# A decoder layer with routed experts: token parts per token tile in the router, and another order at the router's and the program's end

## The chip, the core and the metric

The kernel runs on one core of one Trainium2 chip. The metric is the device time in microseconds (us) of one execution of the whole layer. TensorE, VectorE, ScalarE and GpSimd are called PE, DVE, ACT and POOL, as in the profile; SP issues most DMAs.

## What is computed

One decoder layer over 256 tokens of width 1024, in float32: a combined input projection, a state space branch and an attention branch with gates, an output projection with a residual sum, then a mixture of experts and a gate on a per-layer embedding. The change touches only what follows the residual sum:

```python
# x: (256, 1024) after the attention and state space part
t = rms_norm(x, ffn_norm_g)
logits_grp = t @ w_rg + b_rg;  grp = argmax(logits_grp)          # 4 groups
logits_exp = einsum('td,nde->tne', t, w_re) + b_re                # 8 experts in each group
top_vals, top_idx = top_k(logits_exp[grp], 2)
w = softmax(top_vals) * softmax(logits_grp)[grp]
x = x + sum over e in top_idx of  w_e * (silu(t @ w_g[grp, e]) * (t @ w_u[grp, e])) @ w_d[grp, e]
x = x + sigmoid(rms_norm(x, ple_norm_g) @ w_ple_gate) * (p @ w_ple)
```

## The kernel before, in words

**Numbers in two parts.** Every matmul operand is kept as a high part (a copy by ACT that rounds) and a low part (the rest, by DVE). `split_hi` (L538, 128x2048) and `split_lo` (L855) make them of each 1 MB weight piece; `mm3` (L1412 to L1414) multiplies hi by hi, hi by lo and lo by hi. Pieces come through a ring of eight raw buffers; ACT and DVE run three pieces ahead of PE (`AHEAD`), and a piece's DMA is issued by SP once the piece eight before it is used (`piece_used`).

**The router** starts when DVE has added the output projection to the residual in `x1` (two token tiles of 128 tokens). PE transposes `x1`, multiplies one half of the embedding (`embedding(1)`), the router's logits (L1732) and the other half (`embedding(0)`). ACT takes two transposed banks, squares `x1` for the norm (`square_sums`, L547), rounds all of `x1` into `xnh` (L774, written by chunk of channels), empties the embedding's first bank to `pp` (L777), takes a first exponential (L779), waits for DVE's second sum (`lg_in`, 2), takes the second exponential (L781), and only then empties the other embedding bank (L784). DVE computes the logits, the group maximum and its one-hot (`grp_done`), then the whole low part `xnl` (L894), then reads the ranks of the tokens in their groups, which PE summed from the one-hot (`rank_pe`, L1740 to L1744). From the ranks come the slot and group columns `slotc` and `ohc`, the `plan` (how many blocks there are), ten tables `pma` of 128x128 (one-hot matrices of token against slot, five for each token tile, L1300), two more for the first block (`pm`), and a chain of small operations down to the experts' weights `wl8`.

**The gather** sorts the tokens into slots by matmul, chunk of 128 channels by chunk (L1756): eight matmuls for each of eight chunks, over both token tiles, both parts and two halves of the 640 slots. The chunks alternate between two pairs of PSUM banks. ACT empties the even chunks (L792), DVE the odd ones (L1340), each times the norm's gain. Chunk 0 waits for the whole of `xnh`, `xnl` and `pma`; chunk 1 for `pj_read[G_PLE % 2]`, the embedding copy at L784, which used its banks. Then ACT rounds the first block's tokens in two halves (`tokens_hi`, L789), DVE takes the rest (`tokens_lo`), and PE loads the number of blocks and starts the loop.

**The loop** has four blocks here, one for each group; each has 24 pieces in the order of `MOE`. After the last piece of a block, ACT and DVE make the high and low part of the block's output (`yh` L829, `yl`), which PE multiplies by the transposed one-hot of the tokens (`scatter`, L1779 and L1780), and DVE adds to `x1` (`tokens_added`). Within a block the scatter of the previous one comes after the second piece. After the last block it comes at once, for both token tiles.

**The end.** Once both token tiles are added, PE transposes `x1` (L1467), ACT and DVE make the two parts `ah`, `al` (L567, L882), and PE multiplies them by the gate's weights, four pieces, 22.7 us. Each of four quarters (128 tokens by 512 channels) then goes through a sigmoid on ACT (L842), a product with `pp` and a sum with `x1` on DVE, and a DMA to the output.

What sets the order around the change is the order in which each engine's instructions are written, since every engine works through its own list, and semaphores between the engines.

## Time and profile before

| | us |
|---|---|
| median of 3 timed executions | 652.3 |
| lowest and highest of them | 647.13, 652.65 |
| the profiled execution, its own time | 647.91 |
| its span, from the first to the last instruction | 645.9 |
| busy in the span: PE, DVE, ACT, POOL | 598.4, 514.6, 427.0, 36.8 |
| mean granted TensorE clock, as a share of full speed | 0.981 |

The times below are us from the start of the span of the profiled execution. An engine's busy time doesn't count waits. The chain of waits is the work that ended last, followed back from the end.

### The profile page before, as it was taken

Reading aid. Unit: us, or ns where it says so; the run is one execution under the profiler, and the core shown is the slowest. Engines: PE = TensorE matmul, PEld = TensorE weight load, DVE = VectorE, ACT = ScalarE, POOL = GpSimd, SP = SyncE. Lnnn points to the kernel's source line nnn. Section 1 sums busy time; section 2 is a strip of 40 time slices with the busy share of each in tenths; the row PEclk is TensorE's granted clock in tenths of the full one; section 3 lists DMA queues with packets and bytes.
Section 4 is the critical chain, followed back from the end, with each engine's and each line's share of the span. In section 5 each row is a group of like instructions: output and inputs, shape, how many; then the busy total and the mean of one; then the engine's idle time right before and its main releaser. Section 6 shows DMA issues by size and latency. Waiting matters only on the chain.

```text
span 645.9 us, 10031 instructions
## 1 busy us (share of the span) xinstructions
PE 598.4 (93%) x3559; PEld 508.7 (79%) x3559; DVE 514.6 (80%) x756; ACT 427.0 (66%) x632; POOL 36.8 (6%) x64
## 2 busy tenths in 40 slices
PE   3999999899799899995899999999999999999787
PEld 2988878789799799774788877888778877888565
DVE  4999845876887666668499989999899989999752
ACT  6469775755877944371577778777877778777541
POOL 6002202000011100020000000000000000000000
PEclk9999998899999999996899999999999999999999
DMA  9985423232334346532099999999999998999101
GB/s 239 316 306 180 131 84 113 66 125 90 113 131 131 131 155 245 189 130 66 21 316 363 357 370 333 328 348 373 352 301 355 370 375 319 327 366 340 67 0 66
DMA packets 55285, 145.13 MB, mean 225 GB/s; under 512 B 10033, under 2 KB 10386, under 8 KB 55250
## 3 DMA queue, kind: packets, MB, share of 16 engines
q1 hardware_dynamic: 54906, 144.49, 64.5%
q0 software_dynamic: 288, 0.17, 0.4%
q8 instruction: 21, 0.34, 0.2%
q14 instruction: 14, 0.11, 0.1%
q10 hardware_dynamic: 56, 0.01, 0.0%
HBM read 143.60 MB, written 1.05 MB: 224 GB/s over the span
## 4 chain that ended last, share of the span: by engine, by line
PE 78%; DVE 10%; ACT 6%; issue 4%; DMA 1%; SPq 1%; POOL 0%; ACTq 0%; DVEq 0%
PE pj L1412 18%; PE pj L1414 17%; PE pj L1413 17%; PE sc L1412 4%; PE sc L1414 4%; PE sc L1413 4%; PE pj L1756 2%; DVE wlo L855 1%; ACT whi L538 1%; PE ov L1575 1%; PE tp L1802 1%; PE sc L1556 1%; PE sc L1547 1%; DVE tt L894 1%; PE sc L1538 1%
## 5 line engine op out<-in xcount | busy, mean ns | idle before, releaser
L855 DVE TENSOR_TENSOR wlo<-raw,whi 128x2048 fp32r<-128x2048 f32 x134 | 304.9, 2287 | 32.1 <-ACT whi L538 31.9
L538 ACT ACTIVATE whi<-raw 128x2048 fp32r<-128x2048 f32 x134 | 256.4, 1917 | 46.1 <-PE pj L1414 25.5
L1412 PE MATMUL pj<-whi,hgh 128*128 128x512 f32 x256 | 104.0, 406 | 0.0
L1414 PE MATMUL pj<-whi,hgl 128*128 128x512 f32 x256 | 101.9, 398 | 0.0
L1413 PE MATMUL pj<-wlo,hgh 128*128 128x512 f32 x256 | 101.6, 397 | 0.0
L1412 PE MATMUL pj<-whi,ah 128*128 128x512 f32 x160 | 65.3, 408 | 1.5 <-DVE al L882 1.5
L1413 PE MATMUL pj<-wlo,ah 128*128 128x512 f32 x160 | 63.6, 397 | 0.0
L1414 PE MATMUL pj<-whi,al 128*128 128x512 f32 x160 | 63.5, 397 | 0.0
L1414 PEld LDWEIGHTS pj<-whi,hgl 128*128 128x128 f32 x256 | 48.6, 190 | 11.5
L1412 PEld LDWEIGHTS pj<-whi,hgh 128*128 128x128 f32 x256 | 48.9, 191 | 10.5 <-DVE hgl L894 0.5
L1413 PEld LDWEIGHTS pj<-wlo,hgh 128*128 128x128 f32 x256 | 48.6, 190 | 10.1
L1412 PE MATMUL sc<-whi,ach 128*128 128x512 f32 x128 | 51.0, 398 | 1.9 <-DVE acl L894 1.9
L1414 PE MATMUL sc<-whi,acl 128*128 128x512 f32 x128 | 50.5, 395 | 0.0
L1413 PE MATMUL sc<-wlo,ach 128*128 128x512 f32 x128 | 50.5, 394 | 0.0
L1412 PE MATMUL pj<-ah,whi 128*128 128x256 f32 x160 | 48.0, 300 | 2.4 <-DVE al L882 2.4
L1413 PE MATMUL pj<-al,whi 128*128 128x256 f32 x160 | 46.4, 290 | 0.0
L1414 PE MATMUL pj<-ah,wlo 128*128 128x256 f32 x160 | 46.3, 290 | 0.0
L1412 PEld LDWEIGHTS pj<-whi,ah 128*128 128x128 f32 x160 | 30.6, 191 | 8.8 <-issue 2.4
L1414 PEld LDWEIGHTS pj<-whi,al 128*128 128x128 f32 x160 | 30.4, 190 | 7.2
L1413 PEld LDWEIGHTS pj<-wlo,ah 128*128 128x128 f32 x160 | 30.5, 191 | 6.4
L1412 PEld LDWEIGHTS pj<-ah,whi 128*128 128x128 f32 x160 | 31.6, 198 | 3.3 <-issue 3.3
L803 ACT ACTIVATE ach<-tp 128x256 fp32r<-128x256 f32 x32 | 12.4, 386 | 32.0 <-PE tp L1802 32.0
(312 smaller groups left out, 1032.9 us busy)
## 6 DMA issues: line engine op xcount, KB each, us to landing
raw<-in_w_exp_gate_dram SPq DMA_DIRECT2D x64, 512.0 KB, 4.5
raw<-in_w_exp_up_dram SPq DMA_DIRECT2D x64, 512.0 KB, 5.9
raw<-in_w_exp_down_dram SPq DMA_DIRECT2D x64, 512.0 KB, 5.2
raw<-in_w_in_dram SPq DMA_DIRECT2D x44, 512.0 KB, 5.0
raw<-in_w_attn_up_dram SPq DMA_DIRECT2D x8, 512.0 KB, 4.4
raw<-in_w_out_dram SPq DMA_DIRECT2D x8, 512.0 KB, 4.7
raw<-in_w_ple_gate_dram SPq DMA_DIRECT2D x8, 512.0 KB, 6.4
raw<-in_w_ssm_up_dram SPq DMA_DIRECT2D x4, 512.0 KB, 4.4
```

The costliest lines, as they stand in the source:

```text
L538: e.activation(whi[:, i % NSPL, :], raw[:, i % NRAW, :], ACT.Copy).then_inc(hi_done, 1)
L803: e.activation(ach[:, x % 2], tp[:, 0:FF].rearrange("p (r n) -> p r n", r=2), ACT.Copy).then_inc(m_ach, 1)
L855: w.tensor_tensor(wlo[:, i % NRAW, :], raw[:, i % NRAW, :], whi[:, i % NSPL, :].bitcast(F32), ALU.subtract).then_inc(lo_done, 1)
L894: return w.tensor_tensor(o, x, z, op)
L1412: m.matmul(o, lh, rh, start=start, stop=False, skip_group_check=True)
L1413: m.matmul(o, lh, rl, start=False, stop=False, skip_group_check=True)
L1414: return m.matmul(o, ll, rh, start=False, stop=stop, skip_group_check=True)
L1538: ins = m.transpose(sc[:, r, P * jj:P * jj + P], ex[:, r, jj, :], ident[:])
L1547: ins = m.matmul(sc[:, 1, c0:c0 + NCH], bt[:, r, jj, :], u4[:, k, jj, :], start=True, stop=True)
L1556: ins = m.matmul(sc[32 * i:32 * i + 32, 0, P * jj + 32 * i:P * jj + P], ex[:, r, jj, P - 32:], cz[:, r, jj, 0:CH - i, :].rearrange("p n h ...
L1575: ins = m.matmul(ov[:, c0 + 1:c0 + NCH], cz[:, r, jj, 1:, :].rearrange("p n h -> p (n h)"), rs[:, k % 2, x0:x0 + NCH - 1], start=False, st ...
L1756: ins = m.matmul(gather_bank(c)[:, q], by_chunk(part)[:, t, c], pma[:, t, SLOTS // 2 * q:SLOTS // 2 * q + SLOTS // 2], start=(t == 0 and p ...
```

## The change

The kernel after has the token parts made one token tile at a time: ACT rounds tile 0 before the squares and tile 1 behind them; DVE takes the low part of tile 0 ahead of the logits and of tile 1 between the two halves of the tables. The tables `pma` come ahead of the plan, and PE waits for each token tile's table and parts by itself in chunk 0. ACT empties the second embedding bank before the second exponential, and all eight chunks of the gather; the first half of the first block's tokens is rounded behind chunk 5. In the loop the low part of the last split of a block (`split_lo` of piece 23 + 3) comes behind the two `yl`. At the end PE transposes each token tile when it has been added, and the last quarter of the output goes out in two parts of 256 channels (`OUTS`).

```diff
@@ -92,6 +92,7 @@
 MOE = moe_order()
+OUTS = ((0, 0, 0, 512), (0, 1, 0, 512), (1, 0, 512, 1024), (1, 1, 512, 768), (1, 1, 768, 1024))
 class Steps:
@@ -318,7 +319,7 @@
         m_gat = sem("m_gat")
-        hg_act, hg_dve = sem("hg_act"), sem("hg_dve")
+        hg_act = sem("hg_act")
         hg_end = sem("hg_end")
@@ -342,6 +343,11 @@
             return pj[:, 1 - c % 2, :].rearrange("p (q s) -> p q s", q=2)[:, :, 0:SLOTS // 2]
+
+        def gate_of(i, t, c0, c1):
+
+            k = 4 * i + 2 * t + (c0 - 512 * i) // S
+            return f8[:, k:k + (c1 - c0) // S].rearrange("p c s -> p (c s)")
         def full(eng, G):
@@ -452,13 +458,11 @@
                 load(N_PRE + j, plain(ple[j]), nb)
-            for i in range(2):
-                for t in range(T):
-
-                    sp.wait_ge(o_ready, T * i + t + 1)
-                    c = slice(512 * i, 512 * i + 512)
-                    sp.dma_start(outd[:, t, c], x1[:, t, c]).then_inc(o_out, 16)
-            sp.wait_ge(o_out, 2 * T * 16)
+            for n, (i, t, c0, c1) in enumerate(OUTS):
+
+                sp.wait_ge(o_ready, n + 1)
+                sp.dma_start(outd[:, t, c0:c1], x1[:, t, c0:c1]).then_inc(o_out, 16)
+            sp.wait_ge(o_out, len(OUTS) * 16)
         @block.gpsimd
@@ -766,35 +770,44 @@
             act.wait_ge(pj_read[1], read_count(G_WO + 1))
+            def xn_hi(t):
+
+                e.activation(by_chunk(xnh)[:, t], x1[:, t, :].rearrange("p (j c) -> p c j", c=KC), ACT.Copy)\
+                    .then_inc(xnh_done, 1)
             for k in (2, 3):
...
                     .then_inc(f8_done, 1)
+            xn_hi(0)
             square_sums((yh[:], yl[:]), x1, 2, xsq)
-            e.activation(by_chunk(xnh), x1[:].rearrange("p t (j c) -> p t c j", c=KC), ACT.Copy).then_inc(xnh_done, 1)
+            xn_hi(1)
             act.wait_ge(ple_pe, 1)
...
             e.activation(rt[:, :, 48:52], rt[:, :, 44:48], ACT.Exp).then_inc(lg_exp, 1)
+            full(act, G_PLE)
+            e.activation(pp[:, 0, :], pj[:, G_PLE % 2, :], ACT.Copy).then_inc(pj_read[G_PLE % 2], 1)
             act.wait_ge(lg_in, 2)
             e.activation(rt[:, :, 90:91], rt[:, :, 89:90], ACT.Exp).then_inc(lg_exp, 1)
-            full(act, G_PLE)
-            e.activation(pp[:, 0, :], pj[:, G_PLE % 2, :], ACT.Copy).then_inc(pj_read[G_PLE % 2], 1)
+            def half_hi(h, b):
+                c = slice(KC // 2 * h, KC // 2 * h + KC // 2)
+                e.activation(hgh[:, c], block_tokens(h, b), ACT.Copy).then_inc(m_hgh, 1)
             def tokens_hi(b):
                 for h in range(2):
-                    c = slice(KC // 2 * h, KC // 2 * h + KC // 2)
-                    e.activation(hgh[:, c], block_tokens(h, b), ACT.Copy).then_inc(m_hgh, 1)
-            for c in range(0, KC, 2):
+                    half_hi(h, b)
+            for c in range(KC):
                 act.wait_ge(m_gat, c + 1)
...
                              scale=gains[:, 1, c:c + 1]).then_inc(hg_act, 1)
-            act.wait_ge(hg_act, KC // 2)
-            act.wait_ge(hg_dve, KC // 2)
+                if c == 5:
+                    act.wait_ge(hg_act, 4)
+                    half_hi(0, 0)
+            act.wait_ge(hg_act, KC)
             act.wait_ge(hg_end, 1)
-            tokens_hi(0)
+            half_hi(1, 0)
             act.wait_ge(plan_done, 1)
@@ -835,13 +848,11 @@
             act.wait_ge(xrs, 3)
-            for i in range(2):
-                for t in range(T):
-                    act.wait_ge(gate_pe, T * i + t + 1)
-
-                    e.activation(f8[:, 4 * i + 2 * t:4 * i + 2 * t + 2].rearrange("p c s -> p (c s)"),
-                                 pj[:, i, 512 * t:512 * t + 512], ACT.Sigmoid, scale=nrm[:, 4 + t:5 + t])\
-                        .then_inc(pl_sig, 1)
+            for i, t, c0, c1 in OUTS:
+                act.wait_ge(gate_pe, T * i + t + 1)
+
+                e.activation(gate_of(i, t, c0, c1), pj[:, i, 512 * t + c0 - 512 * i:512 * t + c1 - 512 * i],
+                             ACT.Sigmoid, scale=nrm[:, 4 + t:5 + t]).then_inc(pl_sig, 1)
         @block.vector
@@ -1236,6 +1247,12 @@
                         .then_inc(wr_done, 1)
+            def xn_lo(t):
+
+                dve.wait_ge(xnh_done, t + 1)
+                tt_(by_chunk(xnl)[:, t], x1[:, t, :].rearrange("p (j c) -> p c j", c=KC),
+                    by_chunk(xnh)[:, t].bitcast(F32), ALU.subtract).then_inc(xnl_done, 1)
+            xn_lo(0)
             dve.wait_ge(lg_pe, 1)
@@ -1262,9 +1279,6 @@
             dve.wait_ge(grp_done, 1)
-            dve.wait_ge(xnh_done, 1)
-            tt_(by_chunk(xnl), x1[:].rearrange("p t (j c) -> p t c j", c=KC), by_chunk(xnh).bitcast(F32),
-                ALU.subtract).then_inc(xnl_done, 1)
             dve.wait_ge(rank_pe, 1)
@@ -1275,7 +1289,14 @@
             st.add(w.tensor_scalar(slotc[:, :, NG:NG + 1], R(95, 96), -float(P), None, ALU.add))
-            st.add(w.tensor_scalar(ohc[:, :, NG:NG + 1], R(95, 96), float(P), None, ALU.is_ge))
+            st.do(w.tensor_scalar(ohc[:, :, NG:NG + 1], R(95, 96), float(P), None, ALU.is_ge))
+            for t in range(T):
+                for n in range(NG + 1):
+                    ins = w.tensor_scalar(pma[:, t, P * n:P * n + P], iota[:], slotc[:, t, n:n + 1],
+                                          ohc[:, t, n:n + 1], ALU.is_equal, ALU.mult)
+                ins.then_inc(pm_all, 1)
+                if t == 0:
+                    xn_lo(1)
             st.add(w.reduce_sum(cnt[:, 4:5], cnt[:, 0:4], AX))
@@ -1290,16 +1311,14 @@
                 ins.then_inc(m_pm, 1)
+            def half_lo(h, base, b):
+                dve.wait_ge(m_hgh, base + (h + 1))
+                c = slice(KC // 2 * h, KC // 2 * h + KC // 2)
+                tt_(hgl[:, c], block_tokens(h, b), hgh[:, c].bitcast(F32), ALU.subtract).then_inc(m_hgl, 1)
+
             def tokens_lo(base, b):
                 for h in range(2):
-                    dve.wait_ge(m_hgh, base + (h + 1))
-                    c = slice(KC // 2 * h, KC // 2 * h + KC // 2)
-                    tt_(hgl[:, c], block_tokens(h, b), hgh[:, c].bitcast(F32), ALU.subtract).then_inc(m_hgl, 1)
-            for t in range(T):
-                for n in range(NG + 1):
-                    ins = w.tensor_scalar(pma[:, t, P * n:P * n + P], iota[:], slotc[:, t, n:n + 1],
-                                          ohc[:, t, n:n + 1], ALU.is_equal, ALU.mult)
-            ins.then_inc(pm_all, 1)
+                    half_lo(h, base, b)
             one_hot(0)
@@ -1335,13 +1354,9 @@
             ins.then_inc(wl_done, 1)
-            for c in range(1, KC, 2):
-                dve.wait_ge(m_gat, c + 1)
-                w.tensor_scalar(hga[:, c, 0:SLOTS].rearrange("p (q s) -> p q s", q=2), gather_bank(c),
-                                gains[:, 1, c:c + 1], None, ALU.mult).then_inc(hg_dve, 1)
-            dve.wait_ge(hg_dve, KC // 2)
+            half_lo(0, 0, 0)
             dve.wait_ge(hg_end, 1)
-            tokens_lo(0, 0)
+            half_lo(1, 0, 0)
             nb = dve.value_load(plan[0:1, 0:1], min_val=NG, max_val=NG + 1)
@@ -1363,7 +1378,7 @@
                     last = kind == "g" and h == 1 and x == NE - 1
-                    if not last:
+                    if not last and i < PER_BLOCK - 1:
                         split_lo(N_PRE + i + AHEAD, b)
@@ -1388,19 +1403,19 @@
                         ALU.subtract).then_inc(m_yl, 1)
+                split_lo(N_PRE + PER_BLOCK - 1 + AHEAD, b)
             for t in range(T):
...
             split_lo(N_PRE + 3, nb)
-            for i in range(2):
-                for t in range(T):
-                    dve.wait_ge(pl_sig, T * i + t + 1)
-                    sgm = f8[:, 4 * i + 2 * t:4 * i + 2 * t + 2].rearrange("p c s -> p (c s)")
-                    st.do(tt_(sgm, sgm, pp[:, t, 512 * i:512 * i + 512], ALU.mult))
-                    xs = x1[:, t, 512 * i:512 * i + 512]
-                    tt_(xs, xs, sgm, ALU.add).then_inc(o_ready, 1)
+            for n, (i, t, c0, c1) in enumerate(OUTS):
+                dve.wait_ge(pl_sig, n + 1)
+                sgm = gate_of(i, t, c0, c1)
+                st.do(tt_(sgm, sgm, pp[:, t, c0:c1], ALU.mult))
+                xs = x1[:, t, c0:c1]
+                tt_(xs, xs, sgm, ALU.add).then_inc(o_ready, 1)
         @block.tensor
@@ -1749,24 +1764,25 @@
                     if c >= 2:
-                        pe.wait_ge((hg_act, hg_dve)[c % 2], c // 2)
+                        pe.wait_ge(hg_act, c - 1)
                     for t in range(T):
+                        if c == 0:
+                            pe.wait_ge(pm_all, t + 1)
+                            pe.wait_ge(xnh_done, t + 1)
                         for part in (xnh, xnl):
+                            if c == 0 and part is xnl:
+                                pe.wait_ge(xnl_done, t + 1)
                             for q in range(2):
...
                     ins.then_inc(m_gat, 1)
-            pe.wait_ge(xnh_done, 1)
-            pe.wait_ge(xnl_done, 1)
-            pe.wait_ge(pm_all, 1)
             pe.wait_ge(pj_read[(G_PLE + 1) % 2], read_count(G_PLE + 1))
...
             pe.wait_ge(m_pm, 1)
-            pe.wait_ge(hg_act, KC // 2)
-            pe.wait_ge(hg_dve, KC // 2)
+            pe.wait_ge(hg_act, KC)
             nb = pe.value_load(plan[0:1, 0:1], min_val=NG, max_val=NG + 1)
@@ -1847,8 +1863,13 @@
                 scatter(t, t, nb * 2)
-            pe.wait_ge(m_add, (nb + 1) * T)
-            transposes(x1, xt_banks, xt3)
+            for t in range(T):
+                pe.wait_ge(m_add, nb * T + (t + 1))
+                for k, bank in enumerate(xt_banks):
+                    for q in range(2):
+                        ins = m.transpose(bank[:, q * S + t * P:q * S + t * P + P], x1[:, t, 2 * k + q::KC], ident[:])
+                    if t == T - 1:
+                        ins.then_inc(xt3, 1)
             for j in range(4):
```

## Rows read from the trace of the kernel before

**Rows 1.** The chain of waits around the gather: start us, us, what.

```profile
290.66 3.88 DVE xnl L894
...
303.08 10.25 PE pj L1756 x56
```

**Rows 2.** Stretches around the gather: bounds, us, busy, PEclk, DMA share, GB/s.

```profile
292.60:298.60 6.00, 0.02 (x1) 0.00 (x0) 5.86 (x24) 0.00 (x0) 0.00 (x0) 0.82 0.53 174
298.60:303.10 4.50, 2.49 (x9) 2.12 (x9) 3.64 (x22) 1.19 (x3) 0.00 (x0) 0.50 0.01 4
303.10:306.70 3.60, 3.60 (x14) 3.60 (x14) 2.23 (x9) 0.62 (x1) 0.00 (x0) 0.50 0.00 0
306.70:313.30 6.60, 6.60 (x44) 6.22 (x43) 1.77 (x2) 2.39 (x3) 0.00 (x0) 1.00 0.00 0
...
316.90:320.30 3.40, 3.40 (x10) 2.62 (x9) 1.57 (x1) 1.80 (x1) 0.00 (x0) 0.50 0.01 2
```

**Rows 3.** Timeline of PE and DVE in the router: start us, us, what.

```profile
288.83 0.42 DVE L1249 SCALAR_TENSOR_TENSOR rt<-ov,nrm,wrb 128x36 f32<-128x36 f32 x2 [4.08 <-PE ov L1732]
...
292.25 0.36 PE L1744 MATMUL ov<-rt,ones 128*128 128x4 f32 x2
...
295.13 0.16 DVE L1278 TENSOR_SCALAR ohc<-rt 128x2 f32<-128x2 f32 x1
...
295.79 2.65 DVE L1300 TENSOR_SCALAR pma<-iota,slotc,ohc 128x128 fp32r<-128x128 f32 x10
...
298.87 0.21 DVE L894 TENSOR_TENSOR rt<-rt 128x64 f32<-128x64 f32 x1
```

**Rows 4.** Timeline of ACT in the router.

```profile
285.28 3.97 ACT L774 ACTIVATE xnh<-x 128x2048 fp32r<-128x2048 f32 x1
...
301.92 0.21 ACT L781 ACTIVATE rt<-rt 128x2 f32<-128x2 f32 x1 [10.22 <-DVE rt L894]
...
307.35 0.80 ACT L792 ACTIVATE hga<-pj,gains 128x640 f32<-128x640 f32 x1 [3.63 <-PE pj L1756]
```

**Rows 5.** Timeline of DVE after an inner block, then after the last.

```profile
393.63 2.29 DVE L855 TENSOR_TENSOR wlo<-raw,whi 128x2048 fp32r<-128x2048 f32 x1 [0.22 <-ACT whi L538]
...
607.29 2.29 DVE L855 TENSOR_TENSOR wlo<-raw,whi 128x2048 fp32r<-128x2048 f32 x1
609.49 1.28 DVE L894 TENSOR_TENSOR yl<-sc,yh 128x512 fp32r<-128x512 f32 x2
...
613.88 1.22 DVE L894 TENSOR_TENSOR x<-x,pj 128x1024 f32<-128x1024 f32 x1 [0.49 <-PE pj L1780]
```

**Rows 6.** Timeline of ACT and PE after the last block.

```profile
607.10 0.60 ACT L829 ACTIVATE yh<-sc 128x512 fp32r<-128x512 f32 x1 [0.38 <-PE sc L1414]
...
610.23 0.62 PE L1779 MATMUL pj<-yh,pT 128*128 128x512 f32 x1 [3.17 <-DVE yl L894]
...
615.96 1.57 ACT L567 ACTIVATE ah<-sc,gains 128x256 fp32r<-128x256 f32 x4 [8.27 <-PE sc L1467]
```

**Rows 7.** Stretches at the end of the loop, with the columns of rows 2.

```profile
610.20:613.90 3.70, 3.61 (x8) 2.22 (x8) 1.81 (x3) 0.00 (x0) 0.00 (x0) 0.54 0.00 0
613.90:618.60 4.70, 2.03 (x16) 1.84 (x16) 2.96 (x6) 2.64 (x8) 0.00 (x0) 1.00 0.00 0
```

**Rows 8.** The chain of waits: the first matmul of the gate.

```profile
618.65 0.47 PE pj L1412
```

**Rows 9.** DVE by form: line, what, count, busy us, mean ns, idle before.

```profile
L894 DVE TENSOR_TENSOR ac<-a,pj 128x256 f32<-128x256 f32 x32 | 13.5, 421 | 1.1
...
L894 DVE TENSOR_TENSOR f<-f,pp 128x512 f32<-128x512 f32 x4 | 2.8, 693 | 14.6 <-ACT f L842 14.6
```

**Rows 10.** DMA issues: what, count, KB each, us from issue to landing.

```profile
out_dram<-x SPq DMA_DIRECT2D x4, 256.0 KB, 2.0
```

**Rows 11.** Timeline of POOL and DVE while the router's first operations run.

```profile
289.53 0.41 POOL L524 CAST pT<-mask 128x256 fp32r<-128x256 f32 x1
...
289.71 0.32 DVE L894 TENSOR_TENSOR rt<-rt 128x8 f32<-128x8 f32 x2
```

## The prediction

> **What bounds the kernel now.** I read the page first (busy times and the granted clock in 40 slices), then the chain of waits, then stretches of time around the two places that the change touches, and last the timelines there. PE is busy for 598.4 of the 645.9 us, and the chain of waits is PE's for most of its length. So an edit is worth only what it lets PE start earlier, or what it changes in PE's clock. Two places have a gap. At the router PE has nothing from 292.6 to 298.7 and works 2.49 us in the next 4.5 us, at a granted clock of 0.50, its lower level of 1.2 GHz; the higher, 2.4 GHz, comes back at about 306.7, after 3.6 us of unbroken work [rows 2]. The chain runs there through DVE's whole low part (3.88 us), the tables, the embedding copy, and then the gather, 10.25 us for its last seven chunks [rows 1]. At the end of the loop PE waits 3.17 us for DVE's `yl` [rows 6], does the scatter at a clock of 0.54 and then has 2.03 us of work in 4.7 us [rows 7]. The reader is to see in both that a gap costs twice: the wait, and work at half the clock behind it. A third place, the start of the first block, has 3.4 us at 0.50 too [rows 2].
>
> **Router, up to the tables.** ACT's instructions ahead of the first exponential are the same in sum; the rounding of 3.97 us [rows 4] is cut in two of about 2.0, and the squares come between them, so the norm is known 2.0 us later. The squares end at 285.3, where the rounding starts [rows 4]; POOL adds 1.1, so the norm is there at 286.4 and will be at 288.4, and DVE is let go at 288.83 by PE's logits [rows 3]: no cost, with 0.4 us to spare; without the logits in front it would be paid in full. DVE does the low part of tile 0, 1.95 us, in the 4.08 us that it waits for the logits [rows 3], hidden there. PE's ranks end at 292.25 + 0.36 = 292.6 [rows 3], but DVE reads them only behind the low part, 290.66 + 3.88 = 294.5 [rows 1]. With that gone DVE is there at 292.65, 1.85 us earlier. From there to `ohc` it is 0.8 us (294.46, where the low part's successor starts, to 295.13 + 0.16) and a wait of 0.03: the first table starts at 293.5. Ten tables take 2.65 us [rows 3], five 1.35: tile 0 is ready at 294.9. Then the low part of tile 1, 1.95 us, and five tables again: ready at 298.1. The plan (0.6 us) and `pm` (0.5) come behind, so the chain of small operations starts at 299.1, not 298.87 [rows 3]. In sum: half of chunk 0 can run at 294.9, the other half at 298.1 rather than 298.7 with the first half still to do. Chunk 0 is done at about 299.2, where it was done at 300.8.
>
> **The gather.** The copy at L784 no longer waits behind the second exponential, so chunk 1 follows at once and is done by 301.4; before, it began at 303.08 [rows 1]. But ACT works through its list in order, and the second exponential still stands ahead of its first eviction. That exponential came at 301.92 after 10.22 us of waiting for DVE [rows 4]; it comes at 302.15 now, for DVE's small operations start 0.25 later. The first eviction runs until 302.4 + 0.80 = 303.2, and chunk 2, which needs its banks, starts at 303.25. So one chunk of eight is gained, less 0.2 us. From 303.08 to ACT's eviction at 307.35 [rows 4] PE did two chunks, 3.6 us of it at half the clock; the other five took the remaining 6.0 us, 1.2 each, so at half the clock one is about 2.2. If the clock comes back 3.6 us into the burst as before, chunk 2 ends at 305.45, chunk 3 at 307.3 and chunk 7 at 312.1, where it was 313.3 [rows 1]: **-1.2 us**. The bounds: at full clock throughout, 303.25 + 6 x 1.2 = 310.45, -2.9; at half throughout 303.25 + 6 x 2.2 = 316.45, +3.1. I take the value with the clock as the trace has it. ACT alone can keep up: 0.80 us for a chunk of 1.2; behind chunk 5 it has 0.62 us more, which leaves chunk 7's eviction at most 0.1 late. From the last eviction to the first block all is as before, except that half of the tokens is already rounded; PE didn't wait for that half long, so 0.
>
> **Start of the first block.** It comes as soon after the gather as before, with the same gap. The stretch at half clock, 3.4 us [rows 2], cost about 1.7. It may come or not: between 0 and -1.7, and the same gap had it here, so I take **0**.
>
> **Inner block ends, three of them.** DVE does `yl` at once and the 2.29 us split behind it. Its list is as long as before, and it waited 0.22 us for ACT behind both [rows 5]; PE needs that split only with the third piece, and scatters behind the second. I take **0**, between -0.2 and +0.3 each: the end would be the loop's own instructions, if the split no longer covers them.
>
> **After the last block.** The second `yh` ends at 607.70 [rows 6]. DVE's split from 607.29 to 609.5 stood ahead of `yl` [rows 5]; now `yl` runs from 607.3 to 607.95 and to 608.6, and the scatter starts at 608.0, not 610.23: the gap is 1 us, so the clock should hold and eight matmuls take 1.9 us, not 3.65. But DVE now has the split in front of the sums: it runs until 610.8, and the two sums end at 612.0 and 613.1, where they ended at 613.88 + 1.22 = 615.1 [rows 5]. PE does tile 0's transposes in between, so that ACT starts on the first bank some 0.55 us behind the last sum rather than 0.86 (615.96 [rows 6] less 615.1). The gate's first matmul comes 2.2 to 2.3 us earlier than 618.65 [rows 8]; I take 2.2. Against it: from 609.9 to 616.4 PE has only its 16 transposes, 2.0 us, in 6.5 us. In the trace 2.03 us in 4.7 left the clock up [rows 7], 2.49 in 4.5 us behind an idle 6.0 were at half [rows 2]. The new stretch is the longer and looks more like the second. If the clock is down for 3.6 us of the gate, as in each of the other bursts, that costs half of it, 1.8. So **-0.4 us**, between -2.2 (clock up) and +0.4 (down for 5.2 us).
>
> **Output.** The last quarter in two parts: DVE has four operations of 0.42 for two of 0.69 [rows 9], +0.3; ACT's first part is 0.27 shorter by the same proportion; the last DMA has 128 KB rather than 256. It took 2.0 us to land [rows 10]; at the 330 GB/s that 174 GB/s at a share of 0.53 come to [rows 2], 128 KB are 0.4. Together **-0.35**, between +0.3 and -1.0 (half of the landing saved). I take -0.3.
>
> **Sum.** -1.2 + 0 + 0 - 0.4 - 0.3 = -1.9 us. The profiled execution took 647.9, its span is 645.9 with 2.0 around it, so 646.0 for one like it. The median of the runs shown is 652.3, and 647.13, 652.30 and 652.65 lie in two groups 5 us apart; the profiled one belongs to the lower, and nothing in its trace tells what the upper has more. I go by the median: 652.3 - 1.9 = 650.4.
>
> **The rivals.** (a) The clock stays up where I have it down: in the gather from chunk 2 (-2.9), in the first block (-1.7) and in the gate (-2.2), with -0.3: -7.1, 645.2. For it: shorter gaps all over, and the gather's work now begins in two pieces from 294.9 on. Against it: the longest quiet stretch of each place is still there. All three together get 0.14, one or two of them (648.0 on the middle) 0.24. The Trainium skill (TensorE: Matmul & The Clock Gate, "What's actually happening") says that the check behind the clock runs freely and doesn't start with the kernel. By that rule the same kernel would have each of these stretches in some executions and not in others, and the spread of the runs would stay; the one trace here can't show it.
> (b) DVE and POOL get in each other's way. POOL's norm is 2.0 us later, and so are its copies (0.41 for 256 columns [rows 11], 0.6 for 512) and lie on DVE's first small operations. If each of four such operations waits for a copy of 0.6, the ranks come 2.4 us later, less 0.6 of slack (PE is busy with the embedding until 291.2): +1.8, and the second exponential with them; -0.1 in all, 652.2. Against it: a pair of DVE operations at 289.71 ran in 0.32 us while POOL's copy ran from 289.53 [rows 11]. Chance 0.07. The Trainium skill (SBUF — State Buffer, "SBUF: two separate sides") has such a lock between a GpSimd operation and a VectorE one with two operands in SBUF, where the later waits for the whole of the other; that pair of rows speaks against its biting here.
> (c) The gather doesn't gain, since PE's first chunks only move a wait: chunk 2 starts with ACT's first eviction, and if DVE's chain is 1 us later than I have it, by the low part and the tables, the -1.2 is gone: -0.7, 651.6. Chance 0.12.
> (d) Slower: the gather's work is cut into pieces (294.9, 298.1, 303.25), and the clock stays at half through all of chunks 2 to 7. That is +3.1, and -0.7 for the rest: +2.4, 654.7. It decides from the third chunk at half clock on, for each adds 1.0 to a gain of 1.2 that already has one and a half in it. Against it: the clock came back after 3.6 us of unbroken work [rows 2]. Chance 0.04.
>
> **Numbers.** My forecast, -1.9 give or take 1.2, gets 0.39; (a) 0.38 in its two forms, (b) 0.07, (c) 0.12, (d) 0.04. The range: 643.5 (the lower group of runs with -4) to 653.2 (the upper with +0.5 to +1). More than 1% from before, which is about what a measurement of this kernel can tell from no change, is 6.5 us: all of (a), or a median of after that falls in the lower group of runs, together 0.26. Slower by over 1% needs more than (d): 0.03. Within 1%: 0.71.
>
> **What would show it.** Right: the copy at L784's successor ahead of the second exponential; a wait of ACT for DVE in front of the first `hga`; chunk 2 at 0.1 to 0.3 us behind 303; the scatter 2.2 us earlier at the full clock; DVE's sums straight behind a split; a granted clock of 0.5 at the start of the gate. Wrong: a clock of 1.0 in the gather's chunks or in the gate's first 3 us (then (a)); DVE's small operations further apart than 0.2 us next to POOL's copies (then (b)); PE waiting at an inner block's end.

## The result, and the profile after

| | before | after |
|---|---|---|
| median of 20 runs each, us | 647.41 (644.02 to 652.65) | 643.99 (642.50 to 648.81) |
| ratio, 95% interval | | 0.9945 (0.993 to 0.9961) |
| profiled execution / its span, us | 647.9 / 645.9 | 644.6 / 642.7 |

The kernel after is faster by 3.6 us, between 2.5 and 4.5. The forecast was -1.9, outside of that interval. The time itself, 643.99, lies 6.4 us under the 650.4 predicted and just inside the range: 4.9 of the 6.4 are the base, since the three runs shown had a median of 652.3 and twenty have 647.4.

First the chain of waits of after, around the gather:

```profile
293.82 1.37 DVE pma L1295 x5
295.19 1.96 DVE xnl L905
297.15 1.28 DVE pma L1295 x5
...
302.48 0.21 ACT rt L792
302.69 0.69 ACT hga L803
303.43 9.00 PE pj L1776 x48
312.45 0.80 ACT hga L803
```

The tables and the low part of tile 1 stand where [rows 1] had the whole low part. The second exponential is at 302.48 (302.15 expected), chunk 2 at 303.43 (303.25), and six chunks are left behind it where [rows 1] had seven at 303.08. The stretches with the bounds and columns of [rows 2], then of the end:

```profile
292.60:298.60 6.00, 1.17 (x8) 0.85 (x7) 5.53 (x21) 0.45 (x1) 0.00 (x0) 0.86 0.53 175
298.60:303.10 4.50, 3.45 (x12) 3.05 (x12) 3.71 (x22) 0.62 (x2) 0.00 (x0) 0.50 0.01 4
303.10:306.70 3.60, 3.27 (x12) 3.28 (x13) 1.81 (x11) 1.69 (x3) 0.00 (x0) 0.50 0.00 0
306.70:313.30 6.60, 5.71 (x38) 5.45 (x36) 0.69 (x1) 4.47 (x8) 0.00 (x0) 0.96 0.00 0
...
316.90:320.30 3.40, 3.40 (x16) 2.78 (x15) 2.74 (x3) 2.51 (x2) 0.00 (x0) 1.00 0.32 94
...
613.80:617.40 3.60, 3.57 (x9) 2.82 (x10) 2.84 (x5) 3.60 (x6) 0.00 (x0) 0.50 0.00 0
617.40:638.20 20.80, 20.80 (x89) 16.52 (x87) 5.06 (x7) 2.72 (x5) 0.92 (x2) 0.99 0.07 26
```

The clock is at its lower level, 1.2 GHz, until about 307 in the gather, as before. In the first block (316.9 to 320.3) it is 1.00 where [rows 2] has 0.50, with 16 matmuls for 10. And the half clock is now in the gate, whose first 3.6 us hold 9 matmuls.

DVE and PE behind the last block, from the timeline of after:

```profile
604.77 1.28 DVE L905 TENSOR_TENSOR yl<-sc,yh 128x512 fp32r<-128x512 f32 x2
605.97 2.28 DVE L866 TENSOR_TENSOR wlo<-raw,whi 128x2048 fp32r<-128x2048 f32 x1
608.16 2.35 DVE L905 TENSOR_TENSOR x<-x,pj 128x1024 f32<-128x1024 f32 x2
```

```profile
605.50 0.50 PE L1795 MATMUL pj<-yh,pT 128*128 128x512 f32 x1 [0.94 <-DVE yl L905]
...
609.43 0.71 PE L1870 MATMUL sc<-ident,x 128*128 128x128 f32 x4 [1.68 <-DVE x L905]
...
610.57 0.86 PE L1870 MATMUL sc<-ident,x 128*128 128x128 f32 x4
...
613.83 0.76 PE L1427 MATMUL pj<-whi,ah 128*128 128x512 f32 x1 [1.55 <-DVE al L893]
```

`yl` comes at once and the scatter waits 0.94 us instead of 3.17 [rows 6]; both sums stand straight behind the split; the transposes come tile by tile, and the gate's first matmul takes 0.76 us where 0.47 stood [rows 8].

For comparisons that don't hang on one execution, the trace was cut at five events: the end of the residual sum (t0), the first block's first matmul, the first scatter of the last block, the gate's first matmul, the start of the last quarter's sigmoid (of its first part, where it goes out in two). In us:

| profile | t0 | router and gather | loop | scatter to gate | gate | output |
|---|---|---|---|---|---|---|
| before, 3 profiles | 280.4, 281.2, 282.5 | 35.56 | 293.80 | 8.04 | 22.62 | 4.54 |
| after, 4 profiles | 280.6, 279.1, 279.0, 279.0 | 34.31 | 290.53 | 8.35 | 24.43 | 4.48 |
| difference | | -1.25 | -3.27 | +0.31 | +1.81 | -0.06 |

These sum to -2.5 us behind t0. The rest, up to -3.6, is not explained: it lies ahead of t0, where the change touches nothing, or in half-clock stretches that came oftener or more seldom in the twenty runs than in these few profiles. The 8.04 of before is such a mean: the scatter's eight matmuls ran at half the clock in two of its profiles (8.42 and 8.46 us to the gate) and at the full clock in the third (7.25). All times of single profiles below are lengths of these stages.

### The profile page after: what moved, and what is told of

It reads as the page before. It is cut to its first block, busy times and chain, and to the rows that moved or that the text cites. A ratio compares the mean times of both kernels' runs of the same rounds, so it can differ in the third digit from the quotient of the medians.

```text
span 642.7 us, 10036 instructions
## 1 busy us (share of the span) xinstructions
PE 598.4 (93%) x3559; PEld 508.8 (79%) x3559; DVE 512.1 (80%) x755; ACT 430.4 (67%) x638; POOL 36.6 (6%) x64
## 4 chain that ended last, share of the span: by engine, by line
PE 78%; DVE 9%; ACT 6%; issue 4%; DMA 1%; SPq 1%; POOL 0%; ACTq 0%; DVEq 0%
PE pj L1427 18%; PE pj L1429 18%; PE pj L1428 18%; PE sc L1427 4%; PE sc L1429 4%; PE sc L1428 4%; DVE wlo L866 2%; ACT whi L542 1%; PE pj L1776 1%; PE ov L1590 1%; PE tp L1818 1%; PE sc L1571 1%; PE sc L1562 1%; DVE tt L905 1%; PE sc L1553 1%
```

## The experiments

Each run was compared with the kernel before on the same chip; the ratio has its 95% interval, and 0.001 of it is 0.65 us.

**The parts alone.** Does the router gain by the parts per tile and the tables, or by the one line that frees the bank? And is the end really worth 0.4?

`copy_alone`: the kernel before with one move.

```diff
             e.activation(rt[:, :, 48:52], rt[:, :, 44:48], ACT.Exp).then_inc(lg_exp, 1)
+            full(act, G_PLE)
+            e.activation(pp[:, 0, :], pj[:, G_PLE % 2, :], ACT.Copy).then_inc(pj_read[G_PLE % 2], 1)
             act.wait_ge(lg_in, 2)
             e.activation(rt[:, :, 90:91], rt[:, :, 89:90], ACT.Exp).then_inc(lg_exp, 1)
-            full(act, G_PLE)
-            e.activation(pp[:, 0, :], pj[:, G_PLE % 2, :], ACT.Copy).then_inc(pj_read[G_PLE % 2], 1)
```

> The kernel before, with one edit: ACT copies the second embedding bank ahead of the second exponential instead of behind it. Theory (order of ACT's list): chunk 1 of the gather then follows chunk 0 at about 300.8 instead of 303.1, chunk 2 waits for ACT's first eviction, which still stands behind the exponential, and starts at about 303.2 to 303.4. So this one line gives nearly all that the whole router part gives: the gather's end 1.0 to 1.9 us earlier, -1.2 us in time. Rival (the tables): the gain comes from the token parts per tile and the tables ahead of the plan, and this edit alone gives under 0.3 us, since ACT's chunk 0 and DVE's chunk 1 are late anyway. DVE empties chunk 1 here only behind its chain of small operations (304.6), so chunk 3 may wait some tenths more than in the kernel after.

Measured: 644.11, ratio 0.9944 (0.9911 to 0.9976): some 3.6 us where 1.2 were expected, in an interval from 1.6 to 5.8. Router and gather take 33.86 us, 1.7 less than before's mean and no more than the whole change's 34.31. Chunk 3 has to wait for DVE's copy of bank 1, which starts only when DVE's list has come to it:

```profile
303.36 0.37 DVE L1335 SCALAR_TENSOR_TENSOR wl<-rt,wl 128x8 f32<-128x8 f32 x2
303.64 0.88 DVE L1340 TENSOR_SCALAR hga<-pj,gains 128x640 f32<-128x640 f32 x1
```

```profile
304.58 0.56 PE L1756 MATMUL pj<-pma,xnh 128*128 128x320 f32 x2 [0.97 <-DVE hga L1340]
```

That wait is 0.97 us, and the gather still ends as early as after's. The clock helps it here: it is back at 302.2, and in after's profile only at 307.2. But `sums_first` and `transposes_together` (below) have after's router and the clock back as early behind t0 as here, and their router and gather take 34.17. So in the router the token parts, the tables and the eviction by ACT alone bring nothing that these profiles show beyond the one line. How much of its 1.7 us is the earlier clock, they don't separate.

`yl_first_alone`: the kernel before with the order of the last split.

```diff
-                    if not last:
+                    if not last and i < PER_BLOCK - 1:
                         split_lo(N_PRE + i + AHEAD, b)
...
                         ALU.subtract).then_inc(m_yl, 1)
+                split_lo(N_PRE + PER_BLOCK - 1 + AHEAD, b)
```

> The kernel before, with one edit: the low part of a block's last split comes behind the two yl. Theory: the scatter after the last block starts 2.2 us earlier at the full clock, DVE's sums end 2.0 us earlier, the gate starts about 1.9 us earlier, and of this the clock takes back 1.8 when the granted clock falls to 0.5 in the gate's first 3.6 us: -0.1 to -0.5 us in time, -2 in an execution in which the clock stays up. Inner block ends: no change (under 0.1 us each). Rival (the inner ends): the split is late for the third piece of each next block and PE waits at three inner ends: slower by 0.3 us or more.

Measured: 645.61, 0.9969 (0.994 to 0.9997): -2.0, between -0.2 and -3.9, so the expected -0.1 to -0.5 is not excluded by the runs. The profile says more. The loop is 290.49 like after's, scatter to gate 8.96, and the gate 22.59: the clock was full there, the case for which -2 was expected, though the quiet stretch is the longer one that I had feared:

```profile
611.50:615.50 4.00, 3.38 (x16) 3.22 (x16) 1.85 (x5) 2.15 (x6) 0.00 (x0) 0.57 0.00 0
...
616.00:620.00 4.00, 3.98 (x17) 3.30 (x18) 3.13 (x5) 4.00 (x6) 0.00 (x0) 1.00 0.00 0
```

(The columns are those of [rows 2].) It is half ahead of the gate, over the sixteen transposes, and full in it.

`router_alone`: the kernel after with its end as before (the split ahead of `yl`, the transposes together, four output parts). `after_again`: the kernel after, unchanged. `two_lines`: the two edits above together, on the kernel before.

> The kernel after, with the end of the program and of the blocks as before (split ahead of yl, transposes behind both sums, four output parts): the router part alone. Theory: the gather ends 1.1 us earlier; the first block's 3.4 us at half clock come or don't by the moment at which the clock's check falls, in both kernels alike, so the mean is -1.1 us and single executions lie 1.7 us apart by steps. Rival (the first block): with the new order the clock stays up in the first block as a rule, -2.6 us. The profile tells where PEclk is 0.5.

> The kernel after itself, beside the parts, on the same chip. Theory: -3 us give or take 1, and in each execution the time goes with the mean granted clock: 0.01 less of mean clock is 12.9 us at half the clock and 4 to 6 us more time, in this kernel and in the one before alike. Rival: the time doesn't go with the clock, and the spread of the executions has another source (DMA).

> The kernel before with two edits only: the second embedding bank copied ahead of the second exponential, and the last split behind yl. Theory (these two carry the change): the time of the kernel after within 1 us, -3 us against the kernel before. Rival (the token parts and the tables matter too): 1.5 us or more behind the kernel after.

Measured: `router_alone` 646.32, 0.9976 (0.995 to 1.0003), router and gather 35.07: the half clock began at 294 in this profile, 3 us earlier than in after's, ended at 307.5 (307.2 in after's), and came back from 314.5 to 321 in the first block. `after_again` 644.19, 0.995 (0.9923 to 0.9976). `two_lines` 644.60, 0.9955 (0.993 to 0.9979), stages 33.85, 290.53, 8.57, 22.80. So two moved statements give what the whole change gives, within the intervals; the other edits bring nothing together that can be measured. The intervals are 3 to 4 us wide, though, and `copy_alone` alone lies where the whole change does: that the second statement adds to the first is seen in the stages, not in the medians.

**What holds the gather and the end.** The prediction had the second exponential ahead of ACT's first eviction as the thing that starts chunk 2, and DVE's split ahead of the sums as what the end now pays. Both can be moved. `exp_behind_two` on the kernel after:

```diff
-            act.wait_ge(lg_in, 2)
-            e.activation(rt[:, :, 90:91], rt[:, :, 89:90], ACT.Exp).then_inc(lg_exp, 1)
...
             for c in range(KC):
+                if c == 2:
+                    act.wait_ge(lg_in, 2)
+                    e.activation(rt[:, :, 90:91], rt[:, :, 89:90], ACT.Exp).then_inc(lg_exp, 1)
                 act.wait_ge(m_gat, c + 1)
```

> The kernel after, with the second exponential behind ACT's first two evictions instead of ahead of them. Theory (the exponential holds the first eviction, and PE's chunk 2 with it): the first eviction comes at about 300.0, chunk 2 follows chunk 1 without the 1.4 us wait, the gather ends 1.4 us earlier, and PE's burst begins 5 us earlier as one piece, so the clock comes back earlier: 0.5 to 2 us more. Against the kernel after -1.5 to -3 us. Rival (DVE's chain is the bound): the experts' weights come only behind the exponential, 0.2 us later, and the loop starts when it did: under 0.3 us.

Measured: 643.37, 0.9929 (0.9901 to 0.9957). ACT in it:

```profile
303.15 0.80 ACT L804 ACTIVATE hga<-pj,gains 128x640 f32<-128x640 f32 x1 [7.05 <-PE pj L1777]
305.02 0.80 ACT L804 ACTIVATE hga<-pj,gains 128x640 f32<-128x640 f32 x1 [1.07 <-PE pj L1777]
305.71 0.20 ACT L802 ACTIVATE rt<-rt 128x2 f32<-128x2 f32 x1
306.20 0.80 ACT L804 ACTIVATE hga<-pj,gains 128x640 f32<-128x640 f32 x1 [0.28 <-PE pj L1777]
```

ACT now waits for PE (7.05 us) and no longer for DVE; from 301.68 on PE runs the gather without a stop, and has the full clock back at 304.5. Router and gather take 32.33, -2.0 against after: it was that exponential, with what the earlier clock adds. But the first block had half clock from 314.5 to 318.5 and its loop is 1.6 longer, and the median is only 0.6 to 0.8 below those of the kernel after, where -1.5 to -3 was expected.

`sums_first`, on the kernel after: a block's last split is not done at its end but at the start of the next block, or behind the sums where no block follows. So the sums stand straight behind `yl`.

```diff
-                split_lo(n + AHEAD)
+                if n < N_PRE - 1:
+                    split_lo(n + AHEAD)
...
+                    if i == 0:
+                        split_lo(N_PRE + AHEAD - 1, b)
...
-                split_lo(N_PRE + PER_BLOCK - 1 + AHEAD, b)
             for t in range(T):
                 tokens_added(t, nb * T, t)
+            split_lo(N_PRE + AHEAD - 1, nb)
```

> The kernel after, with DVE's last split of a block moved on behind the loop's end or to the start of the next block, so that the two last sums come straight behind yl. Theory (the split covers the scatter's gain): the sums end 1.2 us earlier than in the kernel after (0.9 to 1.4), the quiet stretch of PE is 5.3 us instead of 6.5, so the gate starts 1.2 us earlier and the clock falls less often: -1.2 to -2.5 us. Rival (the gate start is bound by PE's transposes and ACT's chain anyway): under 0.5 us.

Measured: 643.10, 0.9938 (0.9917 to 0.996); scatter to gate 7.64, -0.7, with the gate again at 24.13. That is less than the expected 1.2 to 2.5, since the split now holds the gate's own low parts:

```profile
606.35 2.35 DVE L905 TENSOR_TENSOR x<-x,pj 128x1024 f32<-128x1024 f32 x2 [0.83 <-PE pj L1799]
608.62 2.29 DVE L866 TENSOR_TENSOR wlo<-raw,whi 128x2048 fp32r<-128x2048 f32 x1
610.82 1.65 DVE L893 SCALAR_TENSOR_TENSOR al<-sc,gains,ah 128x256 fp32r<-128x256 f32 x4
```

`both_moves` has both. `both_moves_2` has them with the split behind the call that makes the gate's own low parts (`split_lo(N_PRE + AHEAD - 1, nb)` below `chunks_lo(10, ...)`).

> The kernel after with both: the second exponential behind two evictions, and the last split behind the sums. Theory: they add, -2.7 to -5 us against the kernel after, near 640. Rival: each gain is taken back by the clock somewhere, the sum is under 1.5 us.

> As both_moves, but the last block's split comes behind the low parts of the gate's input too (in both_moves it held them 0.6 us). No matmul is added. Theory: the gate starts 1.3 us earlier than in the kernel after, the gather ends 1.4 us earlier or 3.5 where the clock comes back: -3 to -4 us against the kernel after, near 641, and still 2 to 3 us behind the version with the added matmuls, for the clock falls in the gaps. Rival (the added matmuls change nothing): both alike.

Measured: `both_moves` 643.06, 0.993 (0.9901 to 0.9958), stages 32.39, 292.10, 7.64, 24.16; `both_moves_2` 639.89, 0.9886 (0.9855 to 0.9917), stages 31.82, 290.59, 7.03, 24.22. The first has half clock at the start of its first block (312.5 to 316.5), the second has not, and the 1.5 us between their loops is just that. So for `both_moves` the rival held (under 1.5 us against after), and `both_moves_2` gains what was expected of it.

**Is it the clock?** Matmuls whose product is never read were added where PE is quiet: n times

```diff
+                    m.matmul(bank[:, 0:P], ident[:], ones[:], start=True, stop=True)
```

`pe_kept_busy`, on the kernel after: 20 ahead of each half of chunk 0, 12 ahead of chunk 2, 14 ahead of the last transposes and 14 ahead of the gate. `pe_kept_half`, on the kernel after too: 10, 10, 12, 6, 6. `both_moves_kept`, on `both_moves_2`: 10, 10, none, 6, 6, and 7 behind the gather.

> The kernel after, with 80 matmuls of ident by ones (128x128, thrown away) in PE's gaps: 20 ahead of each half of chunk 0 of the gather, 12 ahead of chunk 2, 14 ahead of the last transposes, 14 ahead of the gate. They compute nothing that is used. Theory (the gap costs twice, once as work at half the clock): PEclk is 1.00 from the ranks to the first block and in the gate, the gather takes 1.2 us a chunk, so -1.9 in the gather and -1.7 in the gate; chunk 2 starts as before at 303.4. Against the kernel after -3 to -4 us in an execution in which both fell, and the executions spread less. Rival (the clock isn't what makes the gather slow): under 0.5 us, or slower, as the added matmuls run late.

> The kernel after, with thrown away matmuls in PE's gaps again, but half as many, since each took 0.22 us and not 0.11: 10 ahead of each half of chunk 0, 12 ahead of chunk 2, 6 ahead of the last transposes, 6 ahead of the gate. Theory (a gap costs twice): PEclk 1.00 in the gather and in the gate, and now none of them runs into the wanted work: the tables' half chunks start as in the kernel after, chunk 2 when ACT lets it, the gather ends about 1.8 us earlier and the gate 1.7: -2 to -3.5 us against the kernel after. Rival (the added matmuls cost as much as the clock gives): within 0.7 us of it.

> The kernel after with the second exponential behind two evictions, the last block's split behind the last sums and the low parts of the gate's input, and thrown away matmuls: 10 ahead of each half of chunk 0, 7 behind the gather, 6 ahead of the last transposes, 6 ahead of the gate. Theory: the gather ends 3.5 us earlier than in the kernel after, the first block starts at the full clock, the gate starts 1.3 us earlier at the full clock: -5 to -7 us against it, near 638. Rival: under -3.

Measured: `pe_kept_busy` 646.79, 1.0002 (0.9974 to 1.003). The clock was 1.00 at every place of the router, the loop and the gate, and yet nothing was gained: one such matmul takes 0.22 us and not the 0.11 that I had reckoned with. The first 20 end at 297.4, and chunk 0's first half, which stands behind them, starts there and not at 295.3 as in after:

```profile
292.89 4.71 PE L1763 MATMUL tp<-ones,ident 128*128 128x128 f32 x40
```

Router and gather take 35.81 for after's 34.31, scatter to gate 10.04 for 8.35, and the gate gives 1.8 back (22.59). With half as many, `pe_kept_half` has 642.30, 0.993 (0.9904 to 0.9957):

```profile
294.20:303.00 8.80, 8.39 (x64) 8.01 (x65) 7.88 (x35) 1.56 (x3) 0.00 (x0) 1.00 0.12 49
303.00:309.50 6.50, 6.50 (x46) 6.42 (x44) 1.67 (x8) 4.40 (x7) 0.00 (x0) 1.00 0.00 0
612.50:616.00 3.50, 3.45 (x15) 2.86 (x16) 2.74 (x5) 3.50 (x6) 0.00 (x0) 1.00 0.02 5
```

Gather and gate are at full clock; the gate is back at 22.59, so its 1.8 us in after are the clock's and nothing else's. The gather shows the same. Chunk 2 still waits for ACT's first eviction behind the exponential:

```profile
302.38 0.56 PE L1783 MATMUL pj<-pma,xnh 128*128 128x320 f32 x2 [0.24 <-ACT hga L803]
```

It starts 22.87 us behind t0 in this profile and in after's, but the six chunks from there take 7.3 us at the full clock for after's 9.0. Router and gather take 32.66 for 34.31: some 1.7 us of the gather in after are half clock. Its first block had the half clock from 312 to 316 all the same (loop 292.06), which takes most of one of the two gains back; against the kernel after the ratios differ by 1.0 us, the medians by 1.7, where -2 to -3.5 was expected. `both_moves_kept` has 639.08, 0.9866 (0.9831 to 0.99), gate 22.59, but its router and gather take 31.90 for the 31.82 of `both_moves_2`: with the exponential out of the way the added matmuls give nothing there. That it is faster than `both_moves_2` the intervals don't show.

**Is the first block's half clock the change's?** Four more profiles, two of each kernel, unchanged:

> The kernel before once more, for its half-clock stretches. Theory (the first block's stretch and the gather's length at half clock decide the gap between -1.9 and the measured -3.5): the stretch at half clock at the first block is there in most executions of before, 3.4 us, and the gather has 3.6 us or more at half clock. Rival (chance by execution alike in both kernels): it is there as seldom as in the two profiles of after, which have none.

> As before_look1: theory, half clock at the first block in most executions of before; rival, as seldom as in the kernel after.

> The kernel after once more. Theory: no half clock at the first block, half clock in the gate's first 3 to 4 us as in both profiles so far. Rival: either comes and goes by execution as in the kernel before.

> As after_look1: theory, none at the first block and 3 to 4 us in the gate; rival, both come and go.

Measured: single times of 646.21 and 649.99 for before, 642.94 and 643.22 for after. The start of the first block in `before_look1`:

```profile
317.00:321.00 4.00, 4.00 (x19) 3.25 (x20) 1.64 (x2) 3.71 (x3) 0.00 (x0) 1.00 0.01 2
```

and in `before_look2`:

```profile
318.50:322.00 3.50, 3.50 (x10) 2.69 (x9) 1.23 (x1) 2.23 (x2) 0.00 (x0) 0.55 0.01 2
```

The same kernel, 19 matmuls in 4.0 us and 10 in 3.5. The loop takes 294.35 and 294.29 with the half clock there and 292.76 without: 1.55 us. All four profiles of after are without. With after's router in another kernel it came once (`router_alone`) and twice not (`sums_first`, `transposes_together`, below): one in seven with after's router. With before's router it came in two of four (`yl_first_alone` is the fourth, without it). Of the other profiles without added matmuls, `copy_alone`, `two_lines`, `both_moves_2` and `both_moves_2_together` are without it, `exp_behind_two` and `both_moves` have it. That the change makes it rarer is likely by these counts, and not shown.

**Why is the gate at half clock?** The prediction had the length of the quiet stretch as the reason; `yl_first_alone` and `two_lines` have it too, and a full clock (in `two_lines` but for the gate's first 0.5 us). What they lack is the transposes tile by tile. `transposes_together` on the kernel after, and `both_moves_2_together` on `both_moves_2`:

```diff
-            for t in range(T):
-                pe.wait_ge(m_add, nb * T + (t + 1))
-                for k, bank in enumerate(xt_banks):
...
-                    if t == T - 1:
-                        ins.then_inc(xt3, 1)
+            pe.wait_ge(m_add, (nb + 1) * T)
+            transposes(x1, xt_banks, xt3)
```

> The kernel after with the last transposes of both token tiles together behind the second sum, as in the kernel before. Theory (cut in two they leave PE at half the clock one stretch longer): from the scatter to the gate 8.6 to 9.0 us instead of 8.35, but the gate 22.6 instead of 24.4, so 1.2 to 1.6 us faster than the kernel after. Rival (yl_first_alone and two_lines had a full-clock gate by chance): the gate takes 24.4 here too and the kernel is 0.3 to 0.6 us slower than the kernel after.

> both_moves_2 with the last transposes together. Theory: as in transposes_together, the gate takes 22.6 instead of 24.2, scatter to gate 7.4 instead of 7.0: 1 us faster than both_moves_2, near 639. Rival: the gate stays at 24.2 and it is 0.4 us slower.

Measured: `transposes_together` 642.69, 0.9944 (0.9916 to 0.9971):

```profile
611.50:613.40 1.90, 1.90 (x10) 1.90 (x11) 0.00 (x0) 0.77 (x2) 0.00 (x0) 0.50 0.00 0
...
614.60:615.30 0.70, 0.33 (x3) 0.10 (x2) 0.70 (x3) 0.70 (x3) 0.00 (x0) 0.98 0.00 0
...
615.50:617.50 2.00, 2.00 (x10) 1.60 (x10) 1.31 (x4) 2.00 (x2) 0.00 (x0) 1.00 0.00 0
```

The half clock is over the transposes, and gone when the gate begins (its first matmul is at 615.32). PE did nothing but the sixteen transposes since the scatter, and the clock came back with them. In after the quiet is in two parts, 1.68 us ahead of the transposes of tile 0 and 1.55 between the last transposes and the gate, and the gate begins at half clock. Scatter to gate takes 8.97 for 8.35, the gate 22.58 for 24.43: -1.2 in sum. `both_moves_2_together` has 638.61, 0.9877 (0.9845 to 0.9909), with 7.27 and 22.59 for the 7.03 and 24.22 of `both_moves_2`. Over all profiles without added matmuls the line is clean: the eight with transposes per tile have a gate of 24.1 to 24.6 us, the other nine, before's three among them, of 22.6 to 22.8. So the stage is shown, in two pairs of kernels and over all profiles. The whole time is not: by their ratios to the kernel before the two pairs differ by 0.4 us (0.1 against the first runs of after) and 0.6, the same way, and far less than the intervals can separate. `both_moves_2_together` is the fastest without added work, 8.5 us under the median of the kernel before beside it (647.11), though its lead on `both_moves_2` is within the intervals.

## Why the prediction was right or wrong

The steps that failed are the base (the median of three runs) and the term of the first block, put at nothing; at the end of the program the number came out for a wrong reason.

- **The base, 652.3: this step failed.** "I go by the median" took three runs for the kernel; twenty have 647.41, and the profiled execution, 647.9, on which every term was read, was the typical one. That is 4.9 us of the 6.4 by which the time was missed. From the profiled execution the forecast would have been 646.0, 2.0 too slow.
- **Router up to the tables: right.** Tables at 293.82, 295.19 + 1.96, 297.15 for the 293.5, 294.9 and 296.85 of the prediction, 0.3 late; the small chain started late by that and the exponential with it.
- **Gather, -1.2: right in size** (-1.25 in the mean of the profiles) and in place: the second exponential starts chunk 2, and taking it away gives 2.0 more. The six chunks from there took 9.0 us (8.9 forecast), 1.7 of it the price of the half clock, as `pe_kept_half` shows. Wrong in what the gain was laid to: of the edits there, the one moved line has all of it as far as `copy_alone` can tell.
- **First block, 0: this step failed.** "The same gap had it here, so I take 0" turned one execution into a property of the kernel. The stretch is there in two of before's three profiles, 1.55 us each time, and in none of after's four: -1.0 in the mean, -1.55 against the profile that the forecast was built on. The bound of -1.7 was right. Whether the change or chance took the stretch away stays open.
- **Inner ends, 0: right.** In after DVE still waits 0.22 us for ACT behind the two splits, as in [rows 5]:

```profile
387.38 1.28 DVE L905 TENSOR_TENSOR yl<-sc,yh 128x512 fp32r<-128x512 f32 x2
388.58 2.28 DVE L866 TENSOR_TENSOR wlo<-raw,whi 128x2048 fp32r<-128x2048 f32 x1
391.08 2.29 DVE L866 TENSOR_TENSOR wlo<-raw,whi 128x2048 fp32r<-128x2048 f32 x1 [0.22 <-ACT whi L542]
```

- **After the last block, -2.2 + 1.8: both terms came.** The scatter is earlier by 2.2 (292.76 of before's profile without the first block's stretch, less 290.53); to the gate +0.3 of it goes again; the gate's clock costs 1.8. The net is -0.1 for -0.4. But the reason given for the clock was wrong: the transposes tile by tile bring it, not the longer quiet stretch, so the edit that starts ACT 0.6 us earlier loses 1.8 behind it. That the term of 1.8 came out is in this sense luck. And 1.2 us of the gate's earlier start are before's half clock at the scatter, which one of before's three profiles doesn't have: beside that one the gate starts only 1.1 earlier.
- **Output, -0.3: too much**, -0.06 measured. Two issues of 128 KB take 1.9 us to land and one of 256 KB 2.0; halving the bytes took 0.1 us off and not the 0.4 that bytes over bandwidth gave:

```profile
out_dram<-x SPq DMA_DIRECT2D x1, 256.0 KB, 2.0
out_dram<-x SPq DMA_DIRECT2D x2, 128.0 KB, 1.9
```

- **The sum.** -1.25 - 3.27 + 0.31 + 1.81 - 0.06 = -2.5 by the profiles, the low edge of the measured -2.5 to -4.5. Ahead of t0 the profiles of all kernels vary from 279.0 to 283.1 without anything changed there. Four profiles of after have 279.0 to 280.6 and three of before 280.4 to 282.5; whether that is chance, and whether it is the rest, stays open.
- **Rival (a)** in its form "one of the three" is what happened: the first block. (b) was right as a mechanism, smaller than feared (0.7 us for 2.4) and hidden (below). (c) and (d) didn't come.

## What to carry to other kernels

Where an engine's list is in order, ask of each statement that waits what stands behind it and is ready: two such statements, a copy behind an exponential and a subtraction behind a split, give all of this change that could be measured. A stretch at half clock that follows a gap is not a property of the kernel until several profiles show it; price it by its share of them, on both sides. And before work is spread out so that it starts earlier, look at what the clock does behind it: sixteen transposes in two groups had the gate 1.8 us longer in every profile, in one group in none.

## What the runs showed of the hardware

**The clock of the same kernel differs between executions, and the time with it.** Over the 20 runs of after, the time rises by 0.31 us for each us that the mean granted clock says was spent at the lower level (correlation 0.86); over 35 runs of before by 0.27 (0.77). The mean of those 35 is 33.0 us at that level (30.0 to 31.0 in three other sets of runs of before), of after 29.2. The Trainium skill (TensorE: Matmul & The Clock Gate, "What's actually happening") has the check behind the clock running freely rather than with the kernel; the profiles of before's first block, with and without the stretch, agree with that rule.

**DVE and POOL did get in each other's way.** POOL's copies come 2 us later and lie on DVE's first small operations:

```profile
289.76 0.56 DVE L905 TENSOR_TENSOR rt<-rt 128x8 f32<-128x8 f32 x2
290.36 0.47 DVE L905 TENSOR_TENSOR rt<-rt,desc 128x8 f32<-128x8 f32 x1
290.86 0.17 DVE L1277 TENSOR_REDUCE rt<-rt 128x2 f32<-128x8 f32 x1
291.06 0.33 DVE L905 TENSOR_TENSOR rt<-rt 128x8 f32<-128x8 f32 x1
```

```profile
289.61 1.19 POOL L526 CAST yh<-mask 128x512 fp32r<-128x512 f32 x2
290.75 1.18 POOL L526 CAST yl<-mask 128x512 fp32r<-128x512 f32 x2
```

The pair took 0.32 in [rows 11], and a single one of twice the size takes 0.17 to 0.18 elsewhere (`copy_alone` at 298.81 to 300.27). In sum it is some 0.7 us, behind PE's embedding and so free; the prediction's one row to the contrary was not enough. It stands, though: that pair lay beside a cast and wasn't held, so it doesn't come each time. The Trainium skill (SBUF — State Buffer, "SBUF: two separate sides") has a lock between a GpSimd operation and a VectorE one with two inputs in SBUF, and these rows agree with it: the operation at 290.36 ends at 290.83, when POOL's first two casts are done (290.80), and the one with a single input, `TENSOR_REDUCE` at 290.86, kept its 0.17. The pair of [rows 11] doesn't agree.

**An added fp32 matmul of 128 x 128 x 128 takes 0.22 us of PE at the full clock.** It has two records in the trace, which start 0.11 us apart: the 20 ahead of chunk 0 in `pe_kept_busy` are 40 records in 4.71 us.

**Transposes alone brought the clock back.** In `transposes_together` PE did nothing between the scatter and the gate but sixteen transposes, from 611.4 on; the granted clock was 0.50 there and 0.98 from 614.6. `yl_first_alone` has the same, with 1.00 at the gate's first matmul.
